# Modulation in four column groups, four row buffers, softplus at the opening's end, gate products and first spectra later

### Which function is being tuned?

```python
shift_x, scale_x, gate_x = jnp.split(silu(c) @ ada_w + ada_b, 3, axis=-1)
shift_c, scale_c, gate_c = jnp.split(silu(c_ctx) @ ada_w + ada_b, 3, axis=-1)
p_x = (rmsnorm(x, norm_w) * (1.0 + scale_x[:, None]) + shift_x[:, None]) @ w_in
p_c = (rmsnorm(ctx, norm_w) * (1.0 + scale_c) + shift_c) @ w_in
dt = jax.nn.softplus(dt_raw + dt_bias)               # in the SSD group
h = sin(freq * (feats @ w1 + b1)); h = sin(freq * (h @ w2 + b2)); h = sin(freq * (h @ w3 + b3))
F = rfft(concat(h_f, 0, flip(h_b[1:])))              # filters h @ w4, windowed
x = x + gate_x[:, None] * (merge_groups(p_x, y_sx, y_hx, gnorm_w) @ w_out)
```

### What was edited?

The modulation's stationary gets 32 columns (two hold the vectors, the rest are zero), and its four quarters of 512 outputs go to four groups of 32 partitions of one PSUM bank. The weights of it come in eight DMAs instead of four, and are turned into columns by four full transposes instead of sixteen small ones. The row blocks get four buffers, and the first quarter of tokens comes in two halves. Squares stand at every second step of a quarter. The dt transposes and the softplus chain's first part move from iteration 1 to the opening's end, its parts are spread over iteration 1. The gate's eight products move from iterations 1 to 4 to iterations 7 to 9, its two one-row matmuls become one PSUM job in the last iteration. The first spectra's steps are put behind the projections of iteration 6 instead of ahead of them.

```diff
         def modulation(k):
-            pe.wait_ge(self.ada_in[k // 2], 16)
+            pe.wait_ge(self.ada_in[k], 16)
-            for c, out in enumerate(self.row_ps):
-                ins = pe.matmul(out, keep["s_col"][:, k], self.ada[:, k, c * BANK:(c + 1) * BANK], start=(k == 0), stop=(k == KT - 1))
+            for c in range(4):
+                ins = pe.matmul(self.row_ps[c * self.GROUP:(c + 1) * self.GROUP], self.s_wide[:, k], self.ada[:, k, c * BANK:(c + 1) * BANK], start=(k == 0), stop=(k == KT - 1))
...
-            for m in range(2 * KT):
-                ins = pe.transpose(self.mod_ps[:, m], self.mod_rows[:, m * P:(m + 1) * P], keep["eye"][0:2, 0:2])
+            for j in range(4):
+                ins = pe.transpose(self.mod_ps[:, j * P:(j + 1) * P], self.mod_rows[:, j * P:(j + 1) * P], keep["eye"])
...
     def load_row(self, sp, n):
 
-        after(sp, self.S["sq_done"], n - 1)
+        after(sp, self.S["sq_done"], n - 3)
+        if n in (6, 7):
+            sp.wait_ge(self.S["net_mm"], 9)
...
-        self.load_row(sp, 0)
-        self.load_row(sp, 1)
-        for n in range(KT // 2):
-            if n == 1:
-                self.load_row(sp, 2)
-                self.load_row(sp, 3)
-            sp.dma_start(self.ada[:, 2 * n:2 * n + 2], t["ada_w"][2 * n:2 * n + 2, :, 0:2 * D].rearrange("k p n -> p k n")).then_inc(self.ada_in[n], 16)
+        for n in range(KT):
+            if n == KT // 2:
+                for row in range(4):
+                    self.load_row(sp, row)
+            sp.dma_start(self.ada[:, n], t["ada_w"][n, :, 0:2 * D]).then_inc(self.ada_in[n], 16)
...
-                if k < len(rows):
-                    O.square(act, rows[k])
+                if k % 2 == 0 and k // 2 < len(rows):
+                    O.square(act, rows[k // 2])
...
+        dt_transposes()
         project((0, OWN_Q))
...
+        softplus_in()
+        convolve((0, OWN_Q))
...
+    GATE_STEPS = {GATES_AT: (None, 0, 1), GATES_AT + 1: (2, 3, 4), GATES_AT + 2: (5, 6, 7)}
...
-            if k == 1:
-                softplus_in()
-            if k < GATE_AT:
-                gate_product(2 * k - 2)
-            if early:
-                spectra.weigh(dve, 0, 0, ow)
-                spectra.combine(dve, 0, 0, st)
-                spectra.weigh(dve, 0, 1, ow)
+            if k == 1:
+                softplus_out(0)
+            gate_step(k, 0)
             if more:
                 convolve((k, 0))
             else:
                 next(ahead)
-            if k == GATE_AT:
-                for half in range(2):
-                    gate_out(half)
             if early:
-                spectra.combine(dve, 0, 1, st)
-                spectra.weigh(dve, 0, 2, ow)
+                first_batch(0)
```

More of the change, by code:

```diff
@@ L137, in product @@
     for k in range(KT):
-        if between and k == KT - 2:
+        if between and k == KT - 1:
             between()
@@ L310, in tensor @@
         layer(0)
+        modulation(0)
         layer(1)
-        modulation(0)
-        modulation(1)
+        for k in range(1, 5):
+            modulation(k)
         layer(2)
-        for k in range(2, KT):
+        for k in range(5, KT):
             modulation(k)
         pe.wait_ge(S["small_in"], 16 * 9)
+        columns()
         pe.wait_ge(S["net_ang"], 9)
         self.spread(pe, 0)
-        columns()
     def spread(self, pe, q):
@@ L340, in scalar @@
         done = Signals(act, S)
+        act.dma_start(keep["c_col"], t["c_cols"]).then_inc(S["c_in"], 16)
+        for dst, name in ((keep["fb"], "filt_b"), (keep["freq"], "filt_freq")):
+            act.dma_start(dst, t[name]).then_inc(S["net_in"], 16)
         for dst, name in ((keep["eye"], "k_eye"), (keep["nw"], "norm_w"), (keep["ada_b"], "ada_b_cols"), (keep["sides"], "k_sides"), (keep["hy_taps"], "hy_taps"),
@@ L345, in scalar @@
         done(act.activation(keep["s_col"], keep["c_col"], ACT.Silu), "silu_done")
+        act.wait_ge(S["cleared"], 1)
+        done(act.activation(self.s_wide[:, :, 0:2], keep["c_col"], ACT.Silu), "silu_done")
         act.wait_ge(S["prep"], 2)
@@ L350, in scalar @@
                 done.start(act.activation(self.ang[:, c], self.net_ps[c], ACT.Identity, bias=keep["fb"][:, layer:layer + 1], scale=keep["freq"]), "net_ang")
-            if layer < 2:
-                for n in range(2 * layer, 2 * layer + 2):
+            if layer:
+                for n in range(2 * layer - 2, 2 * layer):
                     self.square(act, n)
@@ L356, in scalar @@
                 done.start(act.activation(self.hT[:, c * self.THIRD:(c + 1) * self.THIRD], self.ang[:, c], ACT.Sin), "sin_done")
-        act.wait_ge(S["ada_mm"], KT)
-        for c in range(2):
-            done.start(act.activation(self.mod_rows[:, c * BANK:(c + 1) * BANK], self.row_ps[c], ACT.Copy), "rows_kept")
     def square(self, act, n):
-        act.wait_ge(self.row_in[n % 2], 16 * (n // 2 + 1))
-        row = self.tokens_row[n % 2]
+        act.wait_ge(self.row_in[n % 4], 16 * (n // 4 + 1))
+        row = self.row(n)
         act.activation(row, row, ACT.Square, scale=D ** -0.5, accum_out=self.keep["roots"][:, n:n + 1]).then_inc(self.S["sq_done"], 1)
@@ L594, in ssd @@
     gate_w, gate_sum = keep["gate_w"], keep["gate_sum"]
-    gate_b = gate_w[0][0:1]
+    GATE_ROWS = (0, 32)
+    gate_b = [gate_w[0][row:row + 1, 0:BANK] for row in GATE_ROWS]
     WHOLE, OWN_TILES = [], []
@@ L611, in ssd @@
         JOBS += [(j, q) for q in FIRST for j in ("dt", 0)] if k == 0 else [(k, CTX_Q), (k, 0)]
-        JOBS += [("gate", half) for half in range(2)] if k == GATE_AT else []
         JOBS += [(k, q) for q in (1, 2, 3)] if k else []
+        JOBS += [GATE] if k == N - 1 else []
         JOBS += [(k, OWN_Q)]
@@ L660, in sync @@
         sp.dma_start(w_raw, t["w_in"][TILES[0]]).then_inc(S["w_in"], 16)
+        half = KT // 2
+        for n, sem in enumerate((keep["x_in"][0], keep["x0_late_in"])):
+            cols = slice(n * half, (n + 1) * half)
+            sp.dma_start(O.tokens(0)[:, cols], t["x_t"][0][:, cols]).then_inc(sem, 16)
         for dst, src in ((tri, t["k_tri"][:, 0:2]), (strict, t["k_tri"][:, 2:4]), (taps, t["ssd_taps"]), (dk, t["d_skip"]),
@@ L686, in sync @@
                 store(n // 2 - 2)
[L687 to L695, removed]
-                for half in range(2):
-                    wait_freed(sp, ("gate", half))
-                sp.dma_start(t["gate"], gate_b).then_inc(keep["gate_out"], 16)
-                sp.wait_ge(keep["gate_out"], 16)
+            if n == 2 * FIRST_BATCHES_AT:
                 sp.wait_ge(S["st_mm"], 5 * 3 + 3)
@@ L706, in sync @@
                 spectra.load(sp, 0, 2)
-                for b in range(3):
-                    if b + 3 < BATCHES:
-                        spectra.load(sp, 0, b + 3)
+                for b in range(2):
+                    spectra.load(sp, 0, b + 3)
                     spectra.store(sp, 0, b)
             elif n == 2 * FIRST_BATCHES_AT + 2:
-                for b in (3, 4):
+                for b in range(2, BATCHES):
                     spectra.store(sp, 0, b)
+            for k in GATE_LOADS.get(n, ()):
+                after(sp, S["gate_step"], k - 1)
+                sp.dma_start(gate_w[k % 2], t["ada_w"][k][:, 2 * D:3 * D]).then_inc(gate_in[k % 2], 16)
+        sp.wait_ge(S["gate_step"], KT - 1)
+        for half in range(2):
+            sp.dma_start(gate_b[half], t["gate_b"][:, half * BANK:(half + 1) * BANK]).then_inc(gate_in[0], 16)
         sp.wait_ge(S["w_split"], len(TILES))
@@ L718, in sync @@
         sp.dma_start(keep["h_w_raw"], t["w_in"][T_V]).then_inc(keep["w_in"], 16)
+        wait_freed(sp, GATE)
+        for half in range(2):
+            sp.dma_start(t["gate"][:, half * BANK:(half + 1) * BANK], gate_b[half]).then_inc(keep["gate_out"], 16)
         for k in XS[-2:]:
             store(k)
+        sp.wait_ge(keep["gate_out"], 16 * 2)
     def gpsimd(pool):
@@ L735, in gpsimd @@
             if n == 2 * FIRST_BATCHES_AT + 1:
-                for b in range(3):
-                    spectra.fold(pool, 0, b)
+                spectra.fold(pool, 0, 0)
             split(n)
             if n == 2 * FIRST_BATCHES_AT + 1:
-                for b in range(3, BATCHES):
+                for b in range(1, BATCHES):
                     spectra.fold(pool, 0, b)
@@ L846, in outputs, with dt_transposes @@
             ins.then_inc(S["st_mm"], 1)
+        def dt_transposes():
+            pe.wait_ge(S["dt_kept"], QUARTERS + 1)
+            for n in range(NCH):
+                ins = pe.transpose(ow[:, n // 16, W2 * (n % 16):W2 * (n % 16) + W2], dtT[:, n * P:(n + 1) * P], eye[0:W2, 0:W2])
+            ins.then_inc(S["dt_tr"], 1)
         def dt_sums():
@@ L876, in b_by_c, with gate_row @@
             ins.then_inc(S["cb_mm"], 1)
-        def gate_row(half):
+        def gate_row():
             pe.wait_ge(S["gate_step"], KT)
-            out = take(("gate", half))
```

(107 more changed lines are left out.)

132 lines of the change are left out of this document (64 added, 68 removed).

### Where does the old version spend its time?

How to read it: one execution, slowest core, us unless ns; L and a number is a source line. 1 busy time by engine, 2 the same in 40 slices (tenths; PEclk the granted TensorE clock), 3 DMA queues, 4 the chain that set the end, 5 groups by cost and what they waited for, 6 DMA issues and landing times.

```text
span 1213.2 us, 14769 instructions; the slowest of 8 cores (1195.7 to 1213.2 us)
## 1 busy us (share of the span) xinstructions
PE 1109.3 (91%) x5390; PEld 847.8 (70%) x5390; DVE 725.7 (60%) x1250; ACT 431.4 (36%) x790; POOL 341.2 (28%) x280
## 2 busy tenths in 40 slices
PE   5878998999989999899898999989999899998787
PEld 1245786888767888778677777777777777777343
DVE  4467498787554567646465575655755657556532
ACT  4256342444247244412323324234252342422100
POOL 1100110101111110111543454443545335453400
PEclk9978998999989999989999999989999999999989
DMA  8876111110122110002524233242342423316900
GB/s 273 300 227 208 52 52 54 43 70 19 40 76 74 45 40 23 18 22 68 151 72 122 88 107 121 73 122 87 100 122 79 122 88 99 119 63 196 312 21 35
DMA packets 59382, 121.42 MB, mean 100 GB/s; under 512 B 7720, under 2 KB 27626, under 8 KB 58158
## 3 DMA queue, kind: packets, MB, share of 16 engines
q1 hardware_dynamic: 49678, 94.09, 24.6%
q0 software_dynamic: 5120, 16.78, 4.7%
q10 hardware_dynamic: 4512, 9.60, 2.6%
HBM read 100.06 MB, written 20.39 MB: 99 GB/s over the span
## 4 chain that ended last, share of the span: by engine, by line
PE 60%; DVE 17%; issue 8%; ACT 5%; DMA 5%; POOL 4%; another core or an unknown queue 1%; ACTq 0%; SPq 0%; DVEq 0%; POOLq 0%
PE pj L143 36%; PE quad L1664 4%; PE quad L500 4%; PE pj L762 3%; POOL buffer L2010 2%; PE quad L796 2%; DMA buffer<-scratch_yh 2%; PE quad L299 2%; DVE buffer L1905 2%; PE tr L485 1%; PE tr L2100 1%; PE tr L787 1%; DMA buffer<-in_x_rows 1%; PE quad L2114 1%; PE quad L826 1%
## 5 line engine op out<-in xcount | busy, mean ns | idle before, releaser
L143 PE MATMUL pj<-buffer,buffer 128*128 128x512 f32 (+2 forms) x3216 | 713.3, 379 | 28.1 <-DVE buffer L1280 16.8
L143 PEld LDWEIGHTS pj<-buffer,buffer 128*128 128x128 f32 (+1 forms) x3216 | 556.2, 189 | 155.1 <-DVE buffer L1280 20.9
L1878 DVE SCALAR_TENSOR_TENSOR buffer<-pj,buffer,buffer 128x504 f32<-128x504 f32 (+1 forms) x72 | 51.3, 712 | 193.7 <-ACT buffer L1772 185.7
L1772 ACT ACTIVATE buffer<-pj,buffer 128x512 f32<-128x512 f32 (+1 forms) x72 | 54.2, 753 | 304.4 <-PE pj L143 299.5
L727 POOL TENSOR_TENSOR buffer<-buffer,buffer 128x1024 fp32r<-128x1024 f32 x20 | 49.3, 2466 | 281.6 <-ACT buffer L981 281.6
L2003 POOL TENSOR_TENSOR buffer<-buffer,buffer 128x1024 fp32r<-128x1024 f32 x31 | 74.3, 2396 | 124.8 <-ACT buffer L1757 124.6
L995 ACT ACTIVATE buffer<-pj,buffer 128x512 f32<-128x512 f32 (+1 forms) x52 | 37.9, 728 | 185.2 <-PE pj L143 151.7
L1149 DVE SCALAR_TENSOR_TENSOR buffer<-pj,buffer,buffer 128x504 f32<-128x504 f32 (+2 forms) x52 | 35.5, 682 | 94.9 <-ACT buffer L995 94.5
L2010 POOL DMA_INDIRECT buffer<-scratch_f_spec,buffer x64 | 64.1, 1002 | 74.6 <-DVE buffer L1935 41.3
L500 PE MATMUL quad<-buffer,buffer 128*128 128x256 f32 (+1 forms) x320 | 72.5, 371 | 11.3 <-POOL buffer L550 11.3
L2013 POOL TENSOR_TENSOR buffer<-buffer 128x512 f32<-128x512 f32 x32 | 43.2, 1349 | 130.4 <-DVE buffer L1898 130.4
(11 more groups left out here) (195 smaller groups left out, 1294.6 us busy)
## 6 DMA issues: line engine op xcount, KB each, us to landing
buffer<-in_w_in SPq DMA_DIRECT2D x52, 512.0 KB, 4.0
scratch_f_spec<-buffer SPq DMA_DIRECT2D x64, 256.0 KB, 2.5
buffer<-in_x_rows SPq DMA_DIRECT2D x16, 512.0 KB, 5.3
buffer<-in_ada_w SPq DMA_DIRECT2D x4, 2048.0 KB, 17.1
buffer<-in_x_t SPq DMA_DIRECT2D x4, 2048.0 KB, 14.0
buffer<-in_w_out ACTq DMA_DIRECT2D x8, 1024.0 KB, 17.3
buffer<-in_filt_w SPq DMA_DIRECT2D x33, 128.0 KB, 2.5
buffer<-in_ada_w SPq DMA_DIRECT2D x8, 512.0 KB, 5.4
```

Source lines behind the costliest of these rows:

```text
L143: ins = pe.matmul(out, w[:, a, k], x[b][:, k, at:at + width], start=(k == 0 and n == 0), stop=(k == KT - 1 and n == 2))
L1772: act.activation(conv_of(job), bank(job), ACT.Identity, bias=c[:, 3:4], scale=c[:, 1:2]).then_inc(S["cv_mid"], 1)
L1878: done(dve.scalar_tensor_tensor(a[:, :, 1:GRID_W], b[:, :, 0:GRID_W - 1], c[:, 0:1], a[:, :, 1:GRID_W], ALU.mult, ALU.add), "tap_mid")
```

### How fast was the old version?

| | before |
|---|---|
| median of 3 runs | 1214.53 us (1211.65 to 1224.09) |
| the profiled execution's own time | 1214.98 us |
| its span, slowest core | 1213.2 us |
| spans of the 8 cores | 1195.7 to 1213.2 us |
| TensorE (PE) busy | 1109.3 us, 91% |
| VectorE (DVE) busy | 725.7 us, 60% |
| ScalarE (ACT) busy | 431.4 us, 36% |
| GpSimd (POOL) busy | 341.2 us, 28% |
| DMA in the first 125 us | 30.58 MB, mean 245 GB/s |
| chain that ended last | PE 60%, DVE 17%, issue 8%, ACT 5%, DMA 5%, POOL 4% |

### What happened to the run time?

New time over old: 0.9882, so faster.

The changed kernel is faster by 1.2%: the ratio of its time to the time before is 0.9882, with a 95% interval of 0.9834 to 0.993. On the 1214.53 us of before that is 1200.2 us, a gain of 14.3 us (8.5 to 20.2 by the interval) where 24.5 were predicted. In the 12 timed runs of either kernel the median is 1218.67 us for the changed one (lowest 1196.80) and 1225.66 for the one before (lowest 1211.65); both medians hold runs in which a die's clock was lowered, which the ratio leaves out. The profiled execution took 1196.8 us, with spans of 1182.2 to 1195.0 us on the eight cores (before 1195.7 to 1213.2).

What follows compares the result with a forecast made beforehand. The prediction took an opening that TensorE's projections wait for and SSD iterations with TensorE nearly always busy as bounds. Terms of minus 15, 8, 4, 3, 2 and plus 3 gave minus 29, kept as 25: 1190 us, range 1178 to 1205.

Steps and rivals of the forecast that it cites:

- the first spectra: SSD iteration with the first spectra: TensorE left 7 of 50 us idle there; minus 3 us.
- the gate job: SSD part: one gate job instead of two; minus 2 us.
- the later gate products: Eight gate products placed in iterations whose VectorE has room; plus 3 us.
- the shorter modulation: Opening: four column groups overlap, so 27 us of modulation fall to about 10 and the weights' arrival sets its end.
- tokens start 15 us sooner: Opening: VectorE's first token scaling moves from 56.81 us to near 42; minus 15 us.
- The 4 us that the forecast kept back: Whole kernel: of a summed gain of 29 us only 25 was kept, since the DMA engines may not stay full.
- weights were to land near 36 us: Opening: 8.4 MB of modulation weights, 2.1 of rows and 0.5 of the rest at 329 GB/s land near 36 us.
- The forecast for later quarters: Opening's token quarters: four buffers remove the row wait, 13.5 us a quarter instead of 15.7; minus 8 us.
- The earlier softplus chain: Softplus stretch, TensorE busy 24.53 of 30 us: chain begun earlier and without the gate products; minus 4 us.
- The rival that would have put the time near 1219 us: Column groups run serially and later gate products and sums delay the last iterations' projections; 0.13 for any result within 1%.

### Why was the prediction wrong?

The main cause of the outcome: the kernel is faster because the opening's later quarters of tokens no longer wait for row blocks, because the first spectra stand behind projections, and because one gate job left iteration 5. Where iteration 9 projects the context, core 0 is 19.6 us ahead: 10.3 us from the opening, 7.6 from the iteration with the first spectra, 3.8 from the one that lost the gate job, less 2.4 for the later gate products, and 0.3 between. Of these only the opening's part was tried by a run of its own; the spectra's and the gate job's are read from the lengths of their iterations, which agree between the cores to 0.6 us.

The kernel gained less than forecast because the step meant to be largest, the shorter modulation, gained nothing. Behind it stood a queue of loads that the memory served no faster: 20.04 MB in the first 65 us, 308 GB/s on average.

The forecast said that tokens start 15 us sooner and that this comes in full. The overlap of the column groups was right (1.06 us for four matmuls instead of 3.45). The start came 9.5 us sooner (47.7 against 57.2, median of the cores), and 0.6 us of that was left one quarter later. This is the step that failed, and it failed as addition: I counted each quarter as its own 4.2 MB, 13.5 us, from wherever the first began. Four row blocks (2.1 MB) and the next quarter's tokens (2.1 MB) had to come within the first quarter, and while the modulation was slow part of that had come during it. The 4 us that the forecast kept back in case the DMA engines did not stay full stood for the wrong reason: they were full, with a share of 0.97 to 1.01 from 30 to 70 us, and that is what used the gain up.

With the column groups made to run one after another, and all else as in the changed kernel, the tokens started 3.2 us later and the fourth quarter began at 100.5 us against 100.4: the groups' overlap is worth nothing at the end. With half of the modulation's weights left out (4.2 MB) the second quarter started at 59.5 instead of 72.2 us and iteration 9 came 12.9 us sooner: what held the first quarter was the bytes of the loads, and not TensorE.

A second, smaller part of the same step: weights were to land near 36 us, and the last one was waited for until 40.67, because the first two stretches of 10 us moved 211 and 312 GB/s and not 329. The filter network's chain on VectorE ended at 42.9 us on core 0, so there the modulation could not have been finished much sooner with any weights: with half of them the tokens of core 0 started 0.3 us sooner, though by the median of the cores 3.6.

The forecast for later quarters was 13.5 us each with four row buffers, 8 us less over four. Measured were 14.1 and 14.1 us for the second and third quarter against 17.3 and 18.6, so over the quarters that were free of the first traffic the size was right. With loads only two blocks ahead they went back to 17.1 and 17.4 us and the kernel lost 5.5 us at iteration 9. The whole opening gave 10.3 us on core 0 (8.3 by the median of the cores up to the fourth quarter), where 15 + 8 were forecast: this misses 12.7 us, more than the whole gap of 10.2 between forecast and result.

The earlier softplus chain, with the gate products gone from the first iterations, was forecast at minus 4 and gave 0.3 us on core 0; with the chain alone moved back, iteration 6 started 2.5 us sooner. The step took TensorE's idle 5.5 us in that window for a gap that an earlier start closes. It is the VectorE chain between convolutions that makes it: the waits went from the sums over chunks (2.88 us) to two projections (2.98 and 3.47 us). The gate products had been free in iterations 3 and 4 (38.3 us each with and without them).

The first spectra were forecast at minus 3 and gave 7.6. The idle of TensorE in that stretch fell from 6.9 to 1.2 of 50 us; I had taken under half of an idle time that could be filled nearly whole. The gate job was forecast at minus 2 and gave 3.8 (42.77 to 38.99 us). The later gate products were forecast at plus 3 and cost 2.4 over iterations 7 and 8, 1.2 each. These three came out better than forecast by 7.0 us together (4.6, 1.8 and 0.6), and it is luck that they made up for part of what the opening missed.

From 19.6 us at iteration 9 core 0 keeps 18.2 to its end, and the median spans of the cores with a mean granted clock of 0.962 or more differ by 16.5. The interval of the ratio, 8.5 to 20.2 us around its 14.3, holds both of these; the forecast 24.5 lies outside it.

The rival that would have put the time near 1219 us, column groups one after another and later products holding up the last iterations, didn't come: the groups overlap, and even without that nothing was lost, and the later products cost 1.2 us an iteration.

### What carries over to other kernels?

When a compute step is made shorter, ask what the loads did meanwhile: if the DMA share stands near 1.0 through the step and after it, count the bytes that must have landed by each later point, and take the later of the two sums. A reorder of loads inside a full queue moves the wait and can make it longer: with two row blocks put ahead of the second quarter's tokens that quarter began 3.3 us sooner and took 20.1 us instead of 14.1. Fewer bytes, or a deeper prefetch in a stretch where the queue is not full (the DMA share was 0.56 in 60 to 70 us and 0.63 in 80 to 90 before the change), removes it. An idle stretch of the leading engine is gain only if what it waits for can be moved out of that stretch; a serial chain that is moved as a whole takes its waits along, as the softplus chain did here. And work on an engine with room can be free in one iteration and not in another: the gate products cost nothing in iterations 3 and 4, two in each, and 1.2 us each in iterations 7 and 8, two in the first and three in the second.

### What did the runs show of the hardware?

The rate of loads held over the opening was 320 to 326 GB/s in 40 to 70 us with a DMA share of 0.97 to 1.01, and moving the issues about did not raise it (with the rows ahead of the tokens 294 to 321 GB/s in 60 to 90 us). The page "DMA: Bandwidth & Descriptors" of the Trainium skill, section "Where 436 GB/s comes from", puts the limit of a core's HBM traffic at about 358 GB/s; the windows here lie under that, the highest of 10 us in the changed kernel at 340 GB/s (80 to 90 us).

TensorE's granted clock fell to 0.50, the lower of its two levels, in 50 to 60 us, in the course of an idle time of 6.90 us and of waits for VectorE; the records of the dt projection then came every 0.47 us (3.28 us for 7) instead of every 0.26 near 110 us (1.57 for 6). With the column groups made to run one after another TensorE was busy for 9.19 of the 10 us from 40 on and was granted 1.00 there (0.75 in the changed kernel), and the second quarter began at 72.3 us against 72.2: while loads decided, the clock cost nothing.

One VectorE minimum of 128x576 took 2.81 us while a GpSimd subtraction of 128x1024 ran beside it; an addition of the same shape took 0.76 us alone. From timelines after the change, core 0 and then core 5:

```profile
129.87 0.76 DVE L1333 TENSOR_TENSOR buffer<-buffer,buffer 128x576 f32<-128x576 f32 x1
...
131.66 2.81 DVE L1336 TENSOR_TENSOR buffer<-buffer,buffer 128x576 f32<-128x576 f32 x1
```

```profile
131.50 2.35 POOL L753 TENSOR_TENSOR buffer<-buffer,buffer 128x1024 fp32r<-128x1024 f32 x1 [13.15 <-ACT buffer L1012]
```

```profile
131.64 0.76 DVE L1336 TENSOR_TENSOR buffer<-buffer,buffer 128x576 f32<-128x576 f32 x1
```

```profile
131.70 2.92 POOL L753 TENSOR_TENSOR buffer<-buffer,buffer 128x1024 fp32r<-128x1024 f32 x1 [13.35 <-ACT buffer L1012]
```

On core 0 the minimum began 0.16 us after the subtraction and ended 0.6 us after it. On core 5 the minimum began 0.06 us ahead, took 0.76 us, and it was the subtraction that took longer. All eight cores follow this: on five of them (0, 1, 2, 3 and 6) the subtraction began first and the minimum took 2.81 to 2.90 us, on three (4, 5 and 7) the minimum began first and the subtraction took 2.82 to 2.92 us instead of 2.35. In the kernel before the change, with no subtraction beside it, the same minimum took 0.76 us. So of these two operations, each with two inputs in the on-chip memory, the one that began second waited for the first.
